# A hybrid retention and Hyena layer: weight loads in windows, filter stores on another queue, residual adds on another engine

### What is the reference?

```python
def trunk_layer(x, shift1, scale1, gate1, shift2, scale2, gate2, s0_fwd, s0_bwd, ...):
    h = rmsnorm(x, norm1) * (1 + scale1) + shift1
    proj = h @ w_in                       # 1024 x 5632
    q, k, v, g, hu, g_ret, g_hy = jnp.split(proj, splits, axis=-1)
    o, s_f, s_b = bidir_retention(qh, kh, vh, gamma_f, gamma_b, s0_fwd, s0_bwd)
    y_ret = (jax.nn.silu(g) * head_groupnorm(o)) @ w_ret_o
    u = short_conv3(hu, conv_w, conv_b, grid_w)
    hv, hx1, hx2 = jnp.split(u, 3, axis=-1)
    kers = hyena_filters(L, ...)          # a small MLP, times a window, normalised
    z = hx1 * long_conv(hv, kers[0], hb[0])
    z = hx2 * long_conv(z, kers[1], hb[1])
    y_hy = z @ w_hy_o
    mix = jax.nn.sigmoid(g_ret) * y_ret + jax.nn.sigmoid(g_hy) * y_hy
    x = x + gate1 * (mix @ w_out)
    h2 = rmsnorm(x, norm2) * (1 + scale2) + shift2
    a, bgt = jnp.split(h2 @ w_ffn_in, 2, axis=-1)
    x = x + gate2 * ((jax.nn.silu(a) * bgt) @ w_ffn_out)
    return x, s_f, s_b
```

### What does the change do?

Five things change. `wdma` issues a weight load on GpSimd's queue and, with a window of 2, waits first until the load before the last one has landed; it is used for the weights of retention, merge and feed-forward with that window, and for `w_ada` and the first part of `w_in` without one. Some loads are cut into smaller pieces: `w_in` columns 2048 to 3583 from 1 into 3, `w_o` from 1 into 2, `w_f2` from 2 into 11. The stores of `kfs` are issued by ScalarE instead of GpSimd. The residual add of the merge runs on VectorE instead of GpSimd.

```diff
@@ -125,8 +125,10 @@
         self._commit(reads, writes, (eng, tick))
         self.n_ins += 1
 
-    def dma(self, q, out, in_, **kw):
+    def dma(self, q, out, in_, after=(), **kw):
         deps = self._deps([in_], [out])
+        for k_, v_ in after:
+            deps[k_] = max(deps.get(k_, 0), v_)
         i = self.dma_cnt[q]
         self.dma_cnt[q] += 1
         slot = i % N_DMA_SEMS
@@ -140,6 +142,7 @@
         self._commit([in_], [out], (semkey, val))
         self.all_dma.append((semkey, val))
         self.n_ins += 1
+        return (semkey, val)
 
     def finish(self, eng="sp"):
         last = {}
@@ -320,6 +323,13 @@
         def memset(eng, out, val):
             P.op(eng, lambda e: e.memset(out, val), reads=[], writes=[out])
 
+
+        G.wtok = []
+
+        def wdma(out, in_, window=2):
+            after = [G.wtok[-window]] if (window and len(G.wtok) >= window) else []
+            G.wtok.append(P.dma("pool", out, in_, after=after))
+
         colm = SM[:, 0:96].rearrange("p (a b) -> p a b", a=48)
         A1 = SM[:, 96:112].rearrange("p (a b) -> p a b", a=8)
         A2 = SM[:, 112:128].rearrange("p (a b) -> p a b", a=8)
@@ -369,7 +379,7 @@
         P.dma("pool", ABF[0:64, 8704 + 68608:8704 + 68608 + 2048], pw3_d)
         WA = [bfv(8704 + 12288 + i * 4096, 8, 512) for i in range(5)] + [bfv(8704 + 38912 + i * 4096, 8, 512) for i in range(3)]
         for blk in range(8):
-            P.dma("pool", WA[blk], wada_d[:, blk * 512:(blk + 1) * 512].rearrange("(k p) n -> p k n", p=128))
+            wdma(WA[blk], wada_d[:, blk * 512:(blk + 1) * 512].rearrange("(k p) n -> p k n", p=128), window=0)
         G.fillq = []
 
         def fill(n):
@@ -452,7 +462,8 @@
         H2T = bfv(HB + 70656, 512)
         KOUT = [bfv(HB + 71168 + i * 512, 512) for i in range(4)]
 
-        P.dma("pool", WHU, win_d[:, 2048:3584].rearrange("(k p) n -> p k n", p=128))
+        for cb_ in range(3):
+            wdma(WHU[:, :, cb_ * 512:(cb_ + 1) * 512], win_d[:, 2048 + cb_ * 512:2048 + (cb_ + 1) * 512].rearrange("(k p) n -> p k n", p=128), window=0)
         DIAG = bfv(HB + 60416, 36, 128)
         UBF = [bfv(HB + 65024 + i * 512, 512) for i in range(2)]
         HT_H2 = bfv(HB + 52224, 8, 512)
@@ -543,13 +554,13 @@
                     tt("dve", t, ps[:, :], RN[o], ALU.mult)
                     kre = KOUT[ko % 4]; ko += 1
                     stt(kre, t, 1.0 / L, BIASL[o], ALU.mult, ALU.add)
-                    P.dma("pool", kfs[li, o, 0, fc], kre)
+                    P.dma("act", kfs[li, o, 0, fc], kre)
                     ps2 = bank()
                     for n in range(nT):
                         mm(ps2[:, :], ts_t[:, n * 128:(n + 1) * 128], EOD[o][1][:, n, :], n == 0, n == nT - 1)
                     kim = KOUT[ko % 4]; ko += 1
                     stt(kim, ps2[:, :], 1.0 / L, RN[o], ALU.mult, ALU.mult)
-                    P.dma("pool", kfs[li, o, 1, fc], kim)
+                    P.dma("act", kfs[li, o, 1, fc], kim)
 
         filter_gen(HY["c"], 0)
         filter_gen(HY["s"], 1)
@@ -562,7 +573,7 @@
         for blk in range(12):
             wa = WA[blk % 8]
             if blk >= 8:
-                P.dma("pool", wa, wada_d[:, blk * 512:(blk + 1) * 512].rearrange("(k p) n -> p k n", p=128))
+                wdma(wa, wada_d[:, blk * 512:(blk + 1) * 512].rearrange("(k p) n -> p k n", p=128), window=0)
             pst = bank()
             for j in range(4):
                 for k in range(8):
@@ -818,12 +829,13 @@
         S0F = f32v(7168, 4, 128); S0B = f32v(7680, 4, 128)
 
         for cb_ in range(4):
-            P.dma("pool", WR[:, :, cb_ * 512:(cb_ + 1) * 512], win_d[:, cb_ * 512:(cb_ + 1) * 512].rearrange("(k p) n -> p k n", p=128))
+            wdma(WR[:, :, cb_ * 512:(cb_ + 1) * 512], win_d[:, cb_ * 512:(cb_ + 1) * 512].rearrange("(k p) n -> p k n", p=128))
         for cb_ in range(4):
-            P.dma("pool", WR[:, :, 2048 + cb_ * 512:2048 + (cb_ + 1) * 512], win_d[:, 3584 + cb_ * 512:3584 + (cb_ + 1) * 512].rearrange("(k p) n -> p k n", p=128))
-        P.dma("pool", WRO, wro_d.rearrange("(k p) n -> p k n", p=128))
-        P.dma("pool", WHO, who_d.rearrange("(k p) n -> p k n", p=128))
-        P.dma("pool", WO, wo_d.rearrange("(k p) n -> p k n", p=128))
+            wdma(WR[:, :, 2048 + cb_ * 512:2048 + (cb_ + 1) * 512], win_d[:, 3584 + cb_ * 512:3584 + (cb_ + 1) * 512].rearrange("(k p) n -> p k n", p=128))
+        wdma(WRO, wro_d.rearrange("(k p) n -> p k n", p=128))
+        wdma(WHO, who_d.rearrange("(k p) n -> p k n", p=128))
+        for cb_ in range(2):
+            wdma(WO[:, :, cb_ * 512:(cb_ + 1) * 512], wo_d[:, cb_ * 512:(cb_ + 1) * 512].rearrange("(k p) n -> p k n", p=128))
 
         def proj_tm(hT, col0, dst, func=None):
             for blk in range(4):
@@ -988,7 +1000,7 @@
                     fill(2)
                     t = tmp()
                     tt("dve", t, ps[:, :], G1BC[:, hf * 512:(hf + 1) * 512], ALU.mult)
-                    tt("pool", X1B[:, hf * 512:(hf + 1) * 512], t, xb[:, hf * 512:(hf + 1) * 512], ALU.add)
+                    tt("dve", X1B[:, hf * 512:(hf + 1) * 512], t, xb[:, hf * 512:(hf + 1) * 512], ALU.add)
                 P.dma("pool", x1dst[0][blk * 128:(blk + 1) * 128, :], X1B)
 
         def proj_tm_blk(hT, blk, col0, dst, func=None):
@@ -1035,7 +1047,7 @@
             for cb_ in range(6):
                 wdt = 512 if cb_ < 5 else 256
                 for c0 in (cb_ * 512, DFF + cb_ * 512):
-                    P.dma("pool", WF1[:, :, c0:c0 + wdt], wf1_d[:, c0:c0 + wdt].rearrange("(k p) n -> p k n", p=128))
+                    wdma(WF1[:, :, c0:c0 + wdt], wf1_d[:, c0:c0 + wdt].rearrange("(k p) n -> p k n", p=128))
 
         P.dma("sp", G1BC, gsc[1, :].partition_broadcast(128))
         P.dma("sp", S0F, s0f_d.rearrange("h d v -> d h v"))
@@ -1082,8 +1094,8 @@
         JUNK_F = 71680; XN_F = 72704
         G2 = [f32v(2048, 1024), f32v(3072, 1024)]
         FG = f32v(7168, 1024); OUTT = f32v(8192, 1024)
-        for cb_ in range(2):
-            P.dma("pool", WF2[:, cb_ * 11:(cb_ + 1) * 11, :], wf2_d[cb_ * 1408:(cb_ + 1) * 1408, :].rearrange("(k p) n -> p k n", p=128))
+        for cb_ in range(11):
+            wdma(WF2[:, cb_ * 2:(cb_ + 1) * 2, :], wf2_d[cb_ * 256:(cb_ + 1) * 256, :].rearrange("(k p) n -> p k n", p=128))
         P.dma("sp", G2[0], gsc[2, :].partition_broadcast(128))
         P.dma("sp", G2[1], gsc[3, :].partition_broadcast(128))
         P.dma("sp", FG, fg_d[0, :].partition_broadcast(128))
```

### What did one profiled run look like?

How to read it: one execution, slowest core, us unless ns; L and a number is a source line. 1 busy time by engine, 2 the same in 40 slices (tenths; PEclk the granted TensorE clock), 3 DMA queues, 4 the chain that set the end, 5 groups by cost and what they waited for, 6 DMA issues and landing times.

```text
span 1747.0 us, 19019 instructions; the slowest of 8 cores (1719.2 to 1747.0 us)
## 1 busy us (share of the span) xinstructions
PE 1167.9 (67%) x5776; PEld 545.7 (31%) x5776; DVE 660.2 (38%) x1279; ACT 399.1 (23%) x790; POOL 303.4 (17%) x295
## 2 busy tenths in 40 slices
PE   3046964675987853364674659848505997997996
PEld 0001431332443321132331324323202444444442
DVE  4156634225341392544423343352302134224213
ACT  1022003563125521122213222322101111211210
POOL 3022310004210352000231022212302002001002
PEclk9555976998999966676797869968757998998998
DMA  9932482124443009910013000310795912103002
GB/s 165 165 88 74 143 128 91 37 85 145 154 124 97 1 1 148 182 43 1 1 49 121 25 13 14 104 53 1 115 161 141 162 28 69 49 1 97 25 1 85
DMA packets 78995, 138.98 MB, mean 80 GB/s; under 512 B 6917, under 2 KB 47270, under 8 KB 78896
## 3 DMA queue, kind: packets, MB, share of 16 engines
q0 software_dynamic: 45360, 65.81, 21.5%
q1 hardware_dynamic: 33536, 71.96, 14.2%
HBM read 163.68 MB, written 19.94 MB: 105 GB/s over the span
## 4 chain that ended last, share of the span: by engine, by line
PE 48%; DMA 14%; DVE 12%; issue 10%; ACT 7%; POOL 4%; another core or an unknown queue 3%; SPq 1%; DVEq 1%; ACTq 0%; POOLq 0%
PE ps L274 48%; ACT abf L292 3%; DMA af<-x1s 3%; DMA kfs<-abf 3%; DVE af L307 2%; DVE abf L295 2%; POOL af L295 2%; ACT abf L313 2%; DMA af<-xs 2%; DMA abf<-w_ada 2%; DVE abf L302 2%; DMA abf<-w_in 1%; DVE af L295 1%; DVE abf L309 1%
## 5 line engine op out<-in xcount | busy, mean ns | idle before, releaser
L274 PE MATMUL ps<-abf 128*128 128x512 bf16 (+5 forms) x5572 | 1133.0, 362 | 381.2 <-DVE abf L295 91.9
L274 PEld LDWEIGHTS ps<-abf 128*128 128x128 bf16 (+1 forms) x5572 | 515.5, 104 | 992.6 <-issue 549.8
L295 POOL TENSOR_TENSOR af<-af 128x512 f32<-128x512 f32 x60 | 78.1, 1308 | 609.2 <-DVE af L295 300.1
L295 POOL TENSOR_TENSOR abf<-abf 128x512 bf16<-128x512 bf16 x84 | 103.6, 1248 | 412.6 <-ACT abf L313 223.1
L292 ACT ACTIVATE abf<-ps,sm 128x128 bf16<-128x128 f32 (+1 forms) x220 | 108.6, 502 | 226.1 <-DVE abf L302 160.9
L295 DVE TENSOR_TENSOR abf<-abf 128x512 bf16<-128x512 bf16 x196 | 123.4, 671 | 78.4 <-ACT abf L313 50.1
L295 DVE TENSOR_TENSOR af<-ps,af 128x512 f32<-128x512 f32 x124 | 85.0, 688 | 159.7 <-PE ps L274 139.5
L295 DVE TENSOR_TENSOR abf<-ps,af 128x512 bf16<-128x512 f32 x106 | 71.2, 688 | 189.6 <-PE ps L274 185.5
L313 ACT CAST abf<-ps 128x512 bf16<-128x512 f32 x176 | 97.5, 585 | 164.5 <-PE ps L274 129.0
L302 DVE TENSOR_SCALAR abf<-ps,sm 128x128 bf16<-128x128 f32 x176 | 70.3, 408 | 170.9 <-PE ps L274 107.1
L292 ACT ACTIVATE af<-ps 128x512 f32<-128x512 f32 x114 | 67.5, 597 | 253.6 <-PE ps L274 253.6
(11 more groups left out here) (56 smaller groups left out, 333.9 us busy)
## 6 DMA issues: line engine op xcount, KB each, us to landing
abf<-w_ada POOLq DMA_DIRECT2D x12, 1024.0 KB, 33.6
af<-xc SPq DMA_DIRECT2D x24, 512.0 KB, 8.7
af<-x1s SPq DMA_DIRECT2D x24, 512.0 KB, 4.9
af<-xs SPq DMA_DIRECT2D x20, 512.0 KB, 6.1
abf<-w_f POOLq DMA_DIRECT2D x10, 1024.0 KB, 41.9
abf<-w_in POOLq DMA_DIRECT2D x8, 1024.0 KB, 34.4
abf<-tfc_s SPq DMA_DIRECT2D x24, 256.0 KB, 2.9
abf<-tfs_s SPq DMA_DIRECT2D x24, 256.0 KB, 3.3
```

Of the source, the lines that this page charges most:

```text
L274: P.op("pe", lambda e: e.matmul(out, lhsT=lhsT, rhs=rhs, start=start, stop=stop), reads=[lhsT, rhs], writes=[out], signal=(stop if signal ...
L295: P.op(eng, lambda e: e.tensor_tensor(out=out, in0=in0, in1=in1, op=op), reads=[in0, in1], writes=[out])
```

### How long did it take before?

| what | value |
|---|---|
| time, median of 3 runs | 1748.57 us (1742.54 to 1754.45) |
| profiled execution: its own time | 1748.57 us |
| profiled execution: span of its slowest core | 1747.0 us (cores 1719.2 to 1747.0) |
| busy: TensorE matmul, VectorE, ScalarE, GpSimd | 67%, 38%, 23%, 17% |
| software queue (issued by GpSimd) | 65.81 MB, 21.5% of 16 engines |
| hardware queue | 71.96 MB, 14.2% of 16 engines |
| chain that ended last: TensorE, DMA, VectorE, issue | 48%, 14%, 12%, 10% |

### What did the forecast say?

TensorE is 67% busy, yet its gaps were taken to set the end. From 1748.6 us the forecast took 30 us for the `kfs` stores and 7 us for the residual adds: 1712 us, range 1694 to 1738 us.

### Did it help?

Change in run time: -1.2%.

The changed kernel takes 1729.37 us (median; 1746.25 us before, in the same runs). The ratio of changed to before is 0.9882, with a 95% interval of 0.9846 to 0.9919: faster by 1.2%, or 1746.25 x 0.0118 = 20.6 us.

The account below looks back on a forecast made before the run.

Parts of the forecast that it names:

- the best chance: Whole kernel: faster by over 1%, chance 0.80; within 1% had 0.16, slower by over 1% had 0.04.
- the window: Weight loads on GpSimd's queue: two in flight should keep the queue busy; counted as nothing.
- the first term: Short filter: `kfs` stores on ScalarE's queue no longer stand behind weights; 46.5 - 16, about 30 us gained.
- The main cause: Short filter: the 46.5 us wait for a `kfs` store shrinks on ScalarE's queue; about 30 us gained.
- The 10 us that I left of the wait: Short filter: about 10 us of the 46.5 us `kfs` wait remains, as stores still share DMA engines with weights.
- The 6 us that I took off: Longer filter: it now fetches its windows while weights still stream; some 6 us off the gain.
- The cut of the 3 MB load of `w_in` into three: Weight loads at the start: among the finer pieces, for which nothing was counted.
- The residual add: Merges: adds go from GpSimd, 1.31 us each, to VectorE, 0.69 us; 16 x 0.6, about 7 us gain showing.
- the second long wait: Third merge: 56.8 us for an `x1s` store behind twelve `w_f1` pieces; the window doesn't free it, nothing counted.
- The strongest counter-argument: VectorE stalls in the add; about 35 windowed pieces losing 1.5 us each cost 52 us: about 1764 us.

### Why was the prediction right in direction and range, and which terms were wrong?

The forecast was 1712 us, a gain of 36 us, within 1694 to 1738 us; measured were 1729.37 us and a gain of 20.6 us. It was faster by over 1%, as given the best chance. The total is off because one term was too small, another had the wrong sign and a third, the window, was put at nothing. That the time still lies in the range owes something to luck: the first term brought more than forecast and covered a part of what the others cost.

**The main cause, a store freed from a queue of weights: right, and larger than said.** Before, the chain waited 46.5 us for a 128 KB store (`kfs`) of the short filter, the one for length 256, that stood behind 11 MB of weights in GpSimd's queue. On ScalarE's queue the same wait is 8.4 us, and the short filter ends 39.2 us earlier on the median core. With this store's queue changed alone, the kernel took 0.9794 of its time (0.972 to 0.9869), 36 us less. That is more than the whole change brings (0.9882, 0.9846 to 0.9919), though the ends of the intervals overlap. I had 30 us. The 10 us that I left of the wait were about right. The 6 us that I took off for slower loads in the longer filter didn't come: it takes 74.6 us from the short filter's last store to its own first, 74.0 before. The cut of the 3 MB load of `w_in` into three, which I counted as nothing, is why: without it that stretch takes 79.5 us, and on core 0 the chain waits 13.9 instead of 9.0 us for a load of a filter window.

The Trainium skill says in "DMA: Bandwidth & Descriptors", section "Queues, rings and completion order", that each DMA engine takes turns between the queue rows that it has work for; the store's 8.4 us in a queue without weights agree with that. That a store in GpSimd's queue waits for the weights issued before it is shown here by the 46.5 us, and again in the third merge, where the first `x1s` store lands 1.3 us after the last piece of `w_f1` (78.2 and 76.9 us after the first load was issued).

**The residual add: wrong in sign, and the step that failed.** I priced the move by the length of one add ("16 x 0.6, of which about 7 us should show"). The length was right: 0.69 us each, against a mean of 1.31 us on GpSimd. The sum left out what the add waits for. With the add moved alone the kernel took 1.0055 of its time (1.0004 to 1.0105), 9.6 us more. VectorE runs its list in program order: at the add of a row block it waits until the one output buffer (`X1B`) is stored, 58.9 us in the third merge on core 0, and what stands behind the add waits too. At the end of the first merge that is the normalising of the next block (36.8 us against 35.1 us from the first store to the next block's first product). In the third merge it is the normalising for the feed-forward part (114.5 us against 105.9 us from the first `w_f1` load to the first feed-forward product). On GpSimd the add kept GpSimd waiting, and VectorE got one block further meanwhile. The count was high as well: ten of these adds stood on the chain before (core 1), not 16.

**The window: right for the queue, wrong for the engine that issues.** I counted nothing for the window, since two loads in flight should keep the queue busy. They do: the last piece of `w_f1` lands 78.3 us after the first issue, 76.9 us in a burst before, and in four other kernels with that merge's stores on the same queue it took 75.4 and 75.7 us with windows, 78.4 and 77.3 us in a burst. (With those stores issued by SyncE it took 101.8 us; no run tells whether the window or the other traffic is the reason.) But GpSimd stands still between the issues. With windows and pieces changed alone the kernel took 1.0048 of its time (1.0014 to 1.0082), 8.4 us more: GpSimd came to its first adds 64.6 us after the first load on core 0, where it took 10.6 us before, and the third merge took 112.7 us. I had seen that GpSimd issues the store late, and wrote "I count nothing there".

**The two losses in the third merge are one loss.** The add alone costs 8.6 us there, the window alone 6.8 us, and both together 8.3 us. Either is enough to stop the normalising during the wait. So in the changed kernel, putting the add back on GpSimd leaves that merge at 113.7 us. Both losses come from the second long wait, which the change left alone: the first store of the third merge stands behind 11 MB of `w_f1`. With the stores of that merge issued by SyncE, add and window unchanged, the same add on VectorE waits 0.2 us instead of 58.9, and the kernel takes 0.9735 of the changed one's time (0.962 / 0.9882), 46 us less.

**The strongest counter-argument had the mechanism and the wrong price.** It said that VectorE would stall in the add and not normalise ahead. That happened, for 8 us in the third merge; the 1.5 us for each of some 35 windowed pieces that were to carry it to 1764 us did not (1.4 us for all twelve of `w_f1`).

**The account.** On the median core -39.2 us at the start, +2.2 us in the first merge, +2.4 us from there to the first `w_f1` load and +8.3 us in the third merge make -26.3 us; the span shows -26.5 us. The 2.4 us (299.4 against 297.0) don't show with the add alone (297.6) or the windows alone (296.4); which wait they are stays open. The metric, which goes by the slowest core, shows -20.6 us. In the profiled execution core 6 was the slowest at 1735.8 us, with a mean granted clock of 0.814, where six cores had 0.831 to 0.835. Here is the stretch from 380 to 540 us of the changed kernel on cores 5, 6 and 7 (busy us of PE, PEld, DVE, ACT and POOL, granted clock, DMA share, GB/s):

```profile
380.00:540.00 160.00, 137.75 (x733) 67.40 (x732) 45.54 (x86) 51.44 (x100) 22.47 (x20) 0.97 0.35 116
...
380.00:540.00 160.00, 142.67 (x645) 66.93 (x643) 49.77 (x94) 41.01 (x81) 25.36 (x23) 0.81 0.42 125
...
380.00:540.00 160.00, 143.06 (x668) 67.23 (x667) 49.08 (x94) 43.31 (x85) 24.84 (x22) 0.84 0.41 124
```

Cores 6 and 7 had a clock of 0.81 and 0.84 there and got through fewer matmuls in more busy time. What the clock fell for wasn't tried. It doesn't explain the gap between median core and metric: in six executions of the changed kernel every core's mean clock was 0.825 or more, and they took 1721 to 1726 us, still about 20 us less than the seven shortest before (1742 to 1749 us). The traces are of one execution each, and the median core of the one before, 1742.1 us, is near the top of what fourteen others that went into the ratios show (1733 to 1744 us). That may be a part of the 6 us; they stay open.

### What carries over to other kernels?

When a small store feeds a buffer that the next stage reuses, look at what stands ahead of it in its queue: a store behind 11 MB of weights cost 46 us at one place and 57 us at another, and another issuing engine removed either. Don't price the move of an operation by its length alone: ask what it waits for, and what then waits behind it on an in-order engine; here a shorter add on VectorE cost 8.6 us in one merge. Two changes that block the same overlap cost it once, so undoing one of them gave only 0.5 us back there.

### What I had not expected of the hardware

A load cut into pieces on one queue shortened the waits of another queue: a 256 KB load of a filter window waited 13.9 us on the chain beside a single 3 MB load, and 9.0 us beside three of 1 MB, with the same bytes to move (core 0; 12.3 to 14.3 us on all cores with the single load, 8.1 to 9.5 us with the pieces wherever the load stood on the chain). Why, no run shows. And in the changed kernel a window of two 1 MB loads cost next to no throughput: twelve pieces landed in 78.3 us, in a burst in 76.9 us.
